# Ten of sixteen query pieces on x before its norm, with the norm and the shift put in afterwards

### What does this kernel compute?

```python
x = x + gate1[:, None, :] * (mixed @ w_out[layer])
h2 = modulate(rms_norm(x, norm2_g[layer]), shift2, scale2)   # h * (1 + scale) + shift
x = x + gate2[:, None, :] * peer(h2, w_query[layer], sub_keys[layer], u_experts[layer], v_experts[layer])

# peer: queries, then scores against two sets of keys for each of 8 heads, then the best experts
qh = (xc @ w_query).reshape(PEER_CHUNK, PEER_HEADS, PEER_QDIM)
s1 = jnp.einsum('thd,hnd->thn', qh[..., :PEER_HALF], sub_keys[:, 0])
s2 = jnp.einsum('thd,hnd->thn', qh[..., PEER_HALF:], sub_keys[:, 1])
```

### What does the change do?

Ten query pieces are computed on x that has been turned and scaled by its gain, but not yet multiplied by the roots of the tokens; the shift rides along as two further columns (T to T+2) of the right-hand side. Afterwards each query is multiplied by the roots, laid out as a row, and gets its shift sum added. Three of these corrections are made in one batch, the other seven one per piece. The turned x stays in four PSUM banks, and u is made from it one tile per piece, for the last six query pieces. The 20 matmuls that feed nothing are gone. The keys are fetched when the first branch of the attention is done, into other buffers, and x is stored in two halves. Some buffers of the attention move so that the new ones fit.

```diff
+        def turn_tile(k, tt, marks, turned):
+            b, col = turn_place(k)             # 4 + k // 2, (k % 2) * T
+            if tt == 0 and k % 2 == 0:
+                take(b)
+            PE.wait(marks[tt][k // 4], (s_kept, 16))
+            i = M.transpose(bank[b][:, col + tt * P:col + (tt + 1) * P], x[:, tt, k * P:(k + 1) * P], ident)
...
+        LOWER_ORDER = (0, 2, 1, 3, 4, 6, 5, 7)
+        def lower_scaled(k, hi, lo, j, scaled, turned):
+            b, col = turn_place(k)
+            src, gain, t = bank[b][:, col:col + T], acol[:, 2 * j + 1, k:k + 1], turned[k | 1]
+            m1 = AC.go((t, scaled, *(free[b] if k % 2 else ())), S.activation, hi[:, k, 0:T], src, ACT.Copy, scale=gain)
+            m = VE.go((m1, t, scaled), V.scalar_tensor_tensor, lo[:, k, 0:T], src, gain, hi[:, k, 0:T].bitcast(F32),
+                      ALU.mult, ALU.subtract)
+            free[b] = (m1, m)
+            return m1, m
...
+        def roots_as_row(b):
+            take(b)
+            PE.wait(got["diag", 0], got["diag", 1])
+            for tt in range(NT):
+                i = M.matmul(bank[b][:, tt * P:(tt + 1) * P], one[:, 0:1].to_broadcast([P, P]), diag[:, tt, :],
+                             start=True, stop=True, skip_group_check=True)
+            m = AC.go((PE.done(i),), S.activation, token_row[:, :], bank[b][:, 0:T], ACT.Copy)
...
+        def rooted_and_shifted(b, dst, n, done, row):
+            m1 = AC.go((done,), S.activation, side_sum[:, n:n + 1], bank[b][:, T:T + 1], ACT.Copy)
+            m = VE.go((done, row, m1), V.tensor_tensor, dst, bank[b][:, 0:T], token_row[:, :], ALU.mult)
+            free[b] = (m, m1)
+            return AC.go((m, m1), S.activation, dst, dst, ACT.Identity, bias=side_sum[:, n:n + 1])
...
         for tt in range(NT):
             PE.wait(*got["mixed", 0, tt])
+            AC.wait(*got["mixed", 0, tt])
+        for half in range(2):
+            S.dma_start(keys[half], sub_keys[:, half * PH:(half + 1) * PH, :]).then_inc(s_sk, 16)
...
+        for k in range(KD):                    # within the out-projection's second half
+            turn_tile(k, 0, x_marks, turned2)
...
+        for k in range(KD):
+            turn_tile(k, 1, x_marks, turned2)
+        raw_ready = {k: lower_scaled(k, *raw2, 1, scaled, turned2) for k in LOWER_ORDER}
+        split_lo(c + KW + 1)
+        split(c + KW + 2)
+        for n in range(2):
             square_of(x, 5, x_marks, 1, n)
-        take(5)
-        keep_clock(5, 20)
         diagonals(token_roots(junk_mark[0]))
-        split_lo(c + KW + 1)
-        S.dma_start(x_dram.rearrange("t p d -> p t d"), x[:, :, :]).then_inc(s_park, 16)
-        split_hi(c + KW + 2)
-        h2_ready = modulated_to_u(x, x_marks, scaled, 1, 1)
-        split_lo(c + KW + 2)
+        S.dma_start(x_dram[1], x[:, 1, :]).then_inc(s_park, 16)
...
-        AC.wait((s_park, 16))
-        VE.wait((s_park, 16))
-        take(4), take(5)
-        pair = two_pieces([bank[4][:, 0:T], bank[5][:, 0:T]], h2_ready)
...
+        def raw_query(f, b):
+            take(b)
+            return piece_b([bank[b][:, 0:T + 2]], *RAW2, ready=raw_ready if f == 0 else None,
+                           order=LOWER_ORDER if f == 0 else None)
+
+        def query_fixed(f, b, m):
+            q_there[f] = rooted_and_shifted(b, qhT[:, f, :], f, m, row)
+
+        def tile_fixed(k):
+            b, col = turn_place(k)
+            src, h = bank[b][:, col:col + T], hT[:, k % 4, :]
+            m = VE.go((row, turned2[k | 1]), V.scalar_tensor_tensor, h, src, acol[:, 3, k:k + 1], token_row[:, :],
+                      ALU.mult, ALU.mult)
+            free[b] = (m,)
+            m1 = AC.go((m,), S.activation, u_hi[:, k, :], h, ACT.Identity, bias=acol[:, 2, k:k + 1])
+            h2_ready[k] = (m1, VE.go((m, m1), V.scalar_tensor_tensor, u_lo[:, k, :], h, acol[:, 2, k:k + 1],
+                                     u_hi[:, k, :].bitcast(F32), ALU.add, ALU.subtract))
...
+        m = raw_query(0, 0)
+        side_mark = AC.go((m,), S.activation, side_sum[:, 0:1], bank[0][:, T:T + 1], ACT.Copy)
+        first_there = AC.go((m, junk_mark[0]), S.activation, qhT[:, 0, :], bank[0][:, 0:T], ACT.Copy)
+        free[0] = (first_there,)
+        asked = {f: raw_query(f, f) for f in (1, 2)}
+        row = roots_as_row(3)
...
+        tiles = iter(range(KD))
+        for f in range(3, N_RAW):              # N_RAW = 10
+            m = raw_query(f, (f - 3) % 4)
+            if f > 3:
+                query_fixed(f - 1, (f - 4) % 4, asked[f - 1])
+                tile_fixed(next(tiles))
+            asked[f] = m
+        query_fixed(N_RAW - 1, (N_RAW - 4) % 4, asked[N_RAW - 1])
+        for k in tiles:
+            tile_fixed(k)
+        for f in range(N_RAW, N_QUERY, 2):
+            b = 4 + (f // 2) % 2
             take(b)
-            piece_b([bank[b][:, 0:T]], *U)
+            piece_b([bank[b][:, 0:T]], *U, ready=h2_ready if f == N_RAW else None)
...
-            if 2 < f < N_QUERY - 2:
-                key_scores(f // 2 - 2)
+            for h in {10: (0,), 12: (1, 2), 14: (3, 4)}[f]:
+                key_scores(h)
...
+        AC.wait((s_park, 16 * NT))
+        VE.wait((s_park, 16 * NT))
```

More of the change, by code:

```diff
@@ L50 @@
 U_SHIFT, U_REST = 56, 8
+U_WIDE = T + 16
 N_LAYER = 59 + 2 * KH
@@ L215, in mm3, with piece_b @@
             return M.matmul(o, ll, rh, start=False, stop=stop, skip_group_check=True)
-        def piece_b(o, rhs_hi, rhs_lo, kt=KD, parts=1, last=False, ready=None):
+        def piece_b(o, rhs_hi, rhs_lo, kt=KD, parts=1, last=False, ready=None, order=None):
             s = next_piece(last)
+            order = order or tuple(range(kt))
             for part in range(parts):
-                for k in range(kt):
+                for k in order:
                     if ready is not None:
@@ L225, in piece_b @@
                     i = mm3(o[part], w_hi[:, s, col:col + P], w_lo[:, s, col:col + P],
-                            rhs_hi[:, k, :], rhs_lo[:, k, :], k == 0, k == kt - 1)
+                            rhs_hi[:, k, :], rhs_lo[:, k, :], k == order[0], k == order[-1])
             return used(i)
@@ L520, in build @@
         ph1a = ph1.enter_context(ExitStack())
+        gate = sb(ph1a, "gate", [P, 2 * KD, T])
+        o_hi, o_lo = sb(ph1a, "o_hi", [P, KW, T], F32R), sb(ph1a, "o_lo", [P, KW, T], F32R)
+        y_hi, y_lo = sb(ph1a, "y_hi", [P, KW, T], F32R), sb(ph1a, "y_lo", [P, KW, T], F32R)
         rope_t = sb(ph1a, "rope", [P, 2, T])
@@ L525, in build @@
         cw = sb(ph1a, "cw", [P, KW, TAPS])
-        gate = sb(ph1a, "gate", [P, 2 * KD, T])
         iqT, ikT = sb(ph1a, "iqT", [P, 2, T]), sb(ph1a, "ikT", [P, T])
@@ L536, in build @@
         yc = sb(ph1a, "yc", [P, KW, T])
-        o_hi, o_lo = sb(ph1a, "o_hi", [P, KW, T], F32R), sb(ph1a, "o_lo", [P, KW, T], F32R)
-        y_hi, y_lo = sb(ph1a, "y_hi", [P, KW, T], F32R), sb(ph1a, "y_lo", [P, KW, T], F32R)
         relu = qT[:, 0:2, :]
@@ L1083, in build @@
         p2 = sb(ph1b, "p2", [P, H, T])
-        bias_a, bias_b = sb(ph1b, "bias_a", [P, H, BIAS_W]), sb(ph1b, "bias_b", [P, H, BIAS_W])
-        na_mask = sb(ph1b, "na_mask", [P, GRID_W])
-        sink = sb(ph1b, "sink", [P, H])
         ob_sb = sb(ph1b, "ob_sb", [P, NT, W])
@@ L1093, in build @@
         og, junk = sb(ph1b, "og", [P, 2, W]), sb(ph1b, "junk", [P, 2, W])
+        token_row, side_sum = sb(ph1b, "token_row", [P, T]), sb(ph1b, "side_sum", [P, 3 * KD])
+        na_mask = sb(ph1b, "na_mask", [P, GRID_W])
+        sink = sb(ph1b, "sink", [P, H])
+        ph1c = ph1b.enter_context(ExitStack())
+        bias_a, bias_b = sb(ph1c, "bias_a", [P, H, BIAS_W]), sb(ph1c, "bias_b", [P, H, BIAS_W])
         G.wait_ge(s_naw, 16 * 8)
@@ L1144, in column_scale @@
                          acol[:, 2 * j + 1, :], 1.0, gcol[:, j, :], ALU.add, ALU.mult)
-        diag = space[:, 3, 0:NT * P].rearrange("p (t n) -> p t n", t=NT)
+        diag = junk[:, 0, 0:NT * P].rearrange("p (t n) -> p t n", t=NT)
         def diagonals(r):
@@ L1151, in diagonals, with turn_place, shift_columns @@
                 got["diag", tt] = m
+        def turn_place(k):
+            return 4 + k // 2, (k % 2) * T
+        def turn_tile(k, tt, marks, turned):
[4 more added lines that the diff above has]
+            i = M.transpose(bank[b][:, col + tt * P:col + (tt + 1) * P], x[:, tt, k * P:(k + 1) * P], ident)
+            if tt == NT - 1:
+                turned[k] = PE.done(i)
+        def shift_columns(hi, lo, j, scaled):
+            src = acol[:, 2 * j, :].unsqueeze(2).to_broadcast([P, KD, 2])
+            m1 = AC.go((scaled,), S.activation, hi[:, :, T:T + 2], src, ACT.Copy)
+            return m1, VE.go((m1, scaled), V.tensor_tensor, lo[:, :, T:T + 2], src, hi[:, :, T:T + 2].bitcast(F32),
+                             ALU.subtract)
+        LOWER_ORDER = (0, 2, 1, 3, 4, 6, 5, 7)
[15 more added lines that the diff above has]
+            free[b] = (m,)
+            return m
+        def rooted_and_shifted(b, dst, n, done, row):
```

(65 more changed lines are left out.)

### What did one profiled run look like?

One profiled execution on the slowest core, in us unless ns is written; L12 is line 12 of the kernel. 1 busy time (PEld: TensorE's weight loads), 2 busy tenths in 40 slices (PEclk: granted clock), 3 DMA queues, 4 the chain that ended last, 5 costly groups with the idle time before them and its releaser, 6 DMA issues.

```text
span 1725.7 us, 33390 instructions
## 1 busy us (share of the span) xinstructions
PE 1700.7 (99%) x11670; PEld 1567.1 (91%) x11670; DVE 1328.3 (77%) x2382; ACT 926.5 (54%) x1647; POOL 63.3 (4%) x112
## 2 busy tenths in 40 slices
PE   9999999999999999999999999999999999999997
PEld 8899899989999899999889999999999988888886
DVE  7986778778976788877775999978888766666666
ACT  5454544455454544455554555577777655444553
POOL 0000001000000122100000000000000000000000
PEclk9999999999999999999999999999999999999999
DMA  6555687755445699744344555554444455555554
GB/s 233 174 187 205 209 294 270 250 174 171 159 160 168 221 329 327 238 153 140 123 167 152 173 170 179 182 171 141 141 138 144 141 191 193 194 194 194 191 192 152
DMA packets 90122, 327.30 MB, mean 190 GB/s; under 512 B 11000, under 2 KB 11176, under 8 KB 89584
## 3 DMA queue, kind: packets, MB, share of 16 engines
q1 hardware_dynamic: 79056, 286.45, 48.8%
q0 software_dynamic: 9712, 34.36, 6.0%
q10 hardware_dynamic: 1264, 5.24, 0.8%
HBM read 323.88 MB, written 6.09 MB: 191 GB/s over the span
## 4 chain that ended last, share of the span: by engine, by line
PE 80%; DVE 16%; issue 2%; ACT 1%; DMA 0%; DVEq 0%; ACTq 0%
PE bank L213 24%; PE bank L215 24%; PE bank L214 24%; DVE Z L88 6%; DVE w_lo L190 5%; PE bank L1772 3%; PE bank L284 1%; DVE yc L88 1%; PE bank L276 1%; PE bank L1313 1%; PE bank L484 1%; DVE work L88 1%; DVE rot L88 1%; DVE top L88 1%; PE bank L1264 0%
## 5 line engine op out<-in xcount | busy, mean ns | idle before, releaser
L190 DVE TENSOR_TENSOR w_lo<-raw,w_hi 128x1024 fp32r<-128x1024 f32 x544 | 658.0, 1220 | 154.1 <-ACT w_hi L185 153.3
L185 ACT ACTIVATE w_hi<-raw 128x1024 fp32r<-128x1024 f32 x544 | 572.5, 1054 | 229.2 <-PE bank L215 162.4
L213 PE MATMUL bank<-u_hi,w_hi 128*128 128x256 f32 x2400 | 686.2, 286 | 3.7 <-DVE w_lo L190 3.0
L214 PE MATMUL bank<-u_lo,w_hi 128*128 128x256 f32 x2400 | 674.7, 281 | 0.0
L215 PE MATMUL bank<-u_hi,w_lo 128*128 128x256 f32 x2400 | 674.7, 281 | 0.0
L213 PEld LDWEIGHTS bank<-u_hi,w_hi 128*128 128x128 f32 x2400 | 453.0, 189 | 12.8 <-DVE w_lo L190 4.3
L214 PEld LDWEIGHTS bank<-u_lo,w_hi 128*128 128x128 f32 x2400 | 453.2, 189 | 2.3
L215 PEld LDWEIGHTS bank<-u_hi,w_lo 128*128 128x128 f32 x2400 | 452.9, 189 | 0.0
L215 PE MATMUL bank<-w_hi,a_lo 128*128 128x512 f32 x744 | 290.6, 391 | 0.0
L214 PE MATMUL bank<-w_lo,a_hi 128*128 128x512 f32 x744 | 290.4, 390 | 0.0
L213 PE MATMUL bank<-w_hi,a_hi 128*128 128x512 f32 x744 | 289.9, 390 | 0.0
(11 more groups left out here) (286 smaller groups left out, 1710.6 us busy)
## 6 DMA issues: line engine op xcount, KB each, us to landing
raw<-stream SPq DMA_DIRECT2D x544, 512.0 KB, 3.3
gate<-w_ada POOLq DMA_DIRECT2D x48, 512.0 KB, 6.0
t_rows<-t_by_distance POOLq DMA_DIRECT2D x8, 256.0 KB, 3.1
rpb_rows<-rpb_pad POOLq DMA_DIRECT2D x8, 224.0 KB, 4.1
bias_b<-rpb_rows POOLq DMA_DIRECT2D x16, 96.0 KB, 6.3
bias_a<-t_rows POOLq DMA_DIRECT2D x1, 1536.0 KB, 13.1
x<-x_in ACTq DMA_DIRECT2D x2, 512.0 KB, 5.5
gains_b<-gains POOLq DMA_DIRECT2D x1, 1024.0 KB, 8.7
```

Of the source, the lines that this page charges most:

```text
L185: nc.scalar.activation(w_hi[:, s, :], raw[:, s, :], ACT.Copy).then_inc(s_hi, 1)
L190: nc.vector.tensor_tensor(w_lo[:, s, :], raw[:, s, :], w_hi[:, s, :].bitcast(F32), ALU.subtract).then_inc(s_split, 1)
L213: M.matmul(o, lh, rh, start=start, stop=False, skip_group_check=True)
L214: M.matmul(o, lh, rl, start=False, stop=False, skip_group_check=True)
```

### What were the times without the change?

| | before |
|---|---|
| median of 3 runs | 1727.77 us (1727.47 to 1728.77) |
| the profiled execution | 1727.02 us, its span 1725.7 us |
| TensorE (PE) busy | 1700.7 us, 99% of the span |
| VectorE (DVE) busy | 1328.3 us, 77% |
| ScalarE (ACT) busy | 926.5 us, 54% |
| stretch 878.6 to 886.4 us | PE 7.55 of 7.80 us (52 matmuls), DVE 6.15, ACT 3.75, granted clock 1.00 |
| stretch 900 to 943 us (queries, scores) | PE 43.00 of 43.00 us (370), DVE 23.30, ACT 18.71, clock 1.00 |
| stretch 1150 to 1200 us (pieces alone) | PE 50.00 of 50.00 us (432 matmuls) |

### Faster or slower?

Change in run time: +0.31%.

| | before | after |
|---|---|---|
| median of 8 runs | 1727.46 us (1727.38 to 1728.77) | 1733.32 us (1732.60 to 1734.59) |
| the profiled execution, its span | 1727.02, 1725.7 us | 1734.51, 1733.2 us |
| TensorE, VectorE, ScalarE busy | 1700.7, 1328.3, 926.5 us | 1703.1, 1337.3, 930.6 us |

The change makes the kernel 5.9 us slower: ratio 1.0031, 95% interval [1.0022, 1.0040].

The account below looks back on a forecast made before the run. Around the change TensorE was taken to wait on the vector and scalar engines. A 9.5 us wait less 2.6 us gained gave 6.9 us slower, taken as 6.2: 1734.0 us, range 1727.0 to 1739.5, chance of slower 0.68.

Parts of the forecast that it names:

- The earlier start: Out-projection's end: query 0 starts right after x, three pieces end near 891.9 instead of 894.5 us, gaining about 2.6 us.
- The loop of corrections: VectorE and ScalarE queues from query 4 on: split, correction and tile of u take about 3.8 us against TensorE's 2.8.
- The wait: Query 10 (eleventh piece): TensorE wants all eight tiles by 914.5, the last come near 923.5, about 9.5 us waited.
- the early clearing of the queues: VectorE and ScalarE queues: the batch may clear them earlier, so 6.2 us slower was taken instead of 6.9.
- The way to "not slower": Query 10: engines keep up except u's last tile (about 1.2 us); 1.4 us gained, 1726.4 us; chances 0.13 faster, 0.19 same.

### Why was the prediction right?

The prediction was slower by 6.2 us (1734.0 us); measured were 5.9 us (1733.32 us). It held because it followed the queues and not the sums of work. That the two numbers lie so close is in part luck: its sum gave 6.9 us, 0.7 us were taken off by judgement, and within the sum two errors offset each other. The main cause of the loss is that the last tiles of the modulated x, wanted by the eleventh query piece, come too late: that piece lasts 9.27 us instead of 2.84, and the one behind it runs at half the clock. With the last six query pieces on the x without norm and shift, so that they wait for no tile, the kernel took 1726.23 us, 2.3 us under the kernel before on that chip. With the wait kept, but filled with matmuls that feed nothing so that the clock stays up, it took 1731.76 us, 3.2 us over it.

Point by point:

- The earlier start. Predicted was that three pieces on the x without its roots end 2.6 us earlier; by the timelines it is 3.3 us (891.4 instead of 894.64 us at the start of the fourth piece, on a common clock). The mechanism was as told: the eight tiles pace the first piece, and one split holds back the second. The size was off mainly because the tiles took 0.47 us each instead of 0.55. (In the forecast, 886.0 + 8.4 is 894.4, not 894.5.)
- The loop of corrections. Predicted were 3.8 us per piece, from the durations of five steps; measured are 3.49 us. The mechanism was right and the size a little off. Steps that follow each other on one engine start before the recorded end of the one in front: the low part of a split lasts 1.23 us, but the next step starts 1.14 us after it, and a multiplication of a query by the roots lasts 0.42 us and frees the engine after 0.34. The Trainium skill's page "Perfetto Trace Analysis" (section "Optimizing Scalar/DVE Operations") says that the write acknowledgement of an instruction overlaps with the next one; these rows agree in that the recorded times overlap by 0.08 to 0.09 us, though they do not show what the engine does in them. A loop on one engine should be summed from the starts of the rows, not from their durations.
- The wait. Predicted were about 9.5 us in the eleventh piece; measured are 6.4 us. The last tile came 3.6 us sooner than forecast (921.33 - 1.4 = 919.9 us instead of 923.5). The shorter loop makes 1.6 us of that (0.31 in each of five turns); the first tile came 0.9 us sooner (its low part ends at 900.52 - 1.4 = 899.1 us instead of 900), which fits the early clearing of the queues for which the 0.7 us were taken off; and 1.0 us is a slip in the sum, since five turns of 3.8 us from 900 end at 919 and not at 920. The slow clock took some 0.3 us of it back at the end of the piece.
- What the sum left out. During the wait the granted clock fell from 1.00 to 0.50, the 1.2 GHz level, some 1.9 us after TensorE had stopped, and it stayed there through the whole next piece: 5.11 us instead of 2.84. The Trainium skill's page "TensorE: Matmul & The Clock Gate" (section "HAM oscillation — how this bites in real kernels") describes waits between groups of matmuls, there for transfers, that bring the clock down; this trace agrees, with a wait for VectorE. Filling the wait gave about 2.7 us back, so the clock is a cost of its own and not a part of the wait.
- The two errors offset each other: 6.4 + 2.3 us lost against 9.5 predicted, 3.3 gained against 2.6. Pieces of 258 columns behind the row of roots cost another 0.3 us. In all 6.4 + 2.3 + 0.3 - 3.3 = 5.7 us, beside the 5.9 measured. By the timelines the expert products, which follow the queries, start 5.8 us later (945.78 - 1.4 against 938.59 us), so nearly all of the loss lies in front of them.
- The way to "not slower", that both engines keep up, was a true alternative and not an impossible one. With the same operations in another order (correction and first half of the tile ahead of the split, the last two tiles side by side) the kernel took 1726.37 us, 2.2 us under before, ratio 0.9987 [0.9977, 0.9996]. So it is the order and not the amount of work that makes the change slow.

What stays open: which part of the new order gives how much (the order inside a piece, or the pairing of the last two tiles) was not tried apart. The rows point to the order inside a piece: on a common clock the sixth tile, ahead of any pairing, is ready 4.9 us sooner than in the change as made, and the last tile 5.5 us sooner, which leaves some 0.7 us for the pairing.

### What carries over to other kernels?

Work that is moved off the critical path must still arrive in time: lay out the two helper engines' queues step by step, and look for a loop in which each waits for the other, because its length is the sum of the steps along the way round on both engines and not the work of the busier one (here 3.49 us, where VectorE has 2.28 us of work). Such a loop is mended by order, putting the work that needs nothing from the other engine between the two halves of the exchange; here the turn came down to VectorE's 2.28 us, under the 2.87 us that TensorE needs for a piece. Where TensorE may come to wait, reckon with the slower clock behind the wait too.

### What did the runs show of the hardware?

The granted clock of TensorE fell inside the wait: it was 1.00 until 917 us and near 0.50 from then on, while TensorE had stood still since 915.2 us. It stayed at 0.50 until 927 us, and for the last 5 us of that TensorE was busy without a gap; there a matmul of 256 columns started 0.21 us after the one before it, and 0.12 us at the full clock. A wait of about 2 us in the first layer, the same in both kernels, went the one way or the other: 0.50 in 82 to 84 us in the profile of the change, 1.00 in that of before. That alone shifts one profile against the other by 1.4 us, and is no effect of the change: the same stretch has the full clock in the profile of the kernel whose wait was taken away, which keeps all that the change did ahead of the queries, and 0.50 in those of the other two experiments. So two traces are best lined up on a stretch ahead of the change before their clock times are compared.
